# One stage for output product and feed-forward block, and a recurrent sample step spread over the chunks

## The edit

The feed-forward stage becomes a class `Ffn`, whose engine programs are called at the end of the stage that holds the output product; weight units are counted through both. Behind each output chunk ScalarE makes the upper part of that chunk of `xT`, VectorE the lower part, and each then cuts the next weight unit. The first feed-forward unit waits for lower parts one by one, and the norm's sum comes behind it. The output product waits for its own inputs chunk by chunk. In the RWKV mixer the sample's vectors are transposed within the preparation, and its state update is cut into pieces that stand in the chunk loop. Big buffers share one block of memory (`Slab`).

```diff
-STAGES = {"ffn": ffn_stage, "conv": conv_stage, "rwkv": rwkv_stage, "nsa": nsa_stage}
-PLAN = [("nsa", 0), ("ffn", 0), ("rwkv", 1), ("ffn", 1), ("conv", 2), ("ffn", 2), ("nsa", 3), ("ffn", 3)]
+STAGES = {"conv": conv_stage, "rwkv": rwkv_stage, "nsa": nsa_stage}
+PLAN = [("nsa", 0), ("rwkv", 1), ("conv", 2), ("nsa", 3)]
...
+class Ffn:
...
+    def tensor(self, pe):
...
+        pe.wait_ge(self.lin_used.sem, self.lin_used.at(KC + 1))
+        w.products(pe, acc[0][:, 0:2, :], self.h_hi, self.h_lo, 0, KC, True, True, N0, ready=self.h_ready)
+        pe.wait_ge(self.summed.sem, self.summed.at(KC - 1))
+        norm_pe(self.core, pe, acc[1][:, 2:4, :], "ffn_norm")
+        w.products(pe, acc[0][:, 2:4, :], self.h_hi, self.h_lo, 0, KC, True, True, N0 + 1)
...
+def out_pe(pe, ffn, hi, lo, n0, ready, ready_rest=0):
+
+    used = ffn.lin_used
+    with pe.Fori(0, KC // 2) as j:
+        for u in range(2):
+
             pe.wait_ge(used.sem, used.at(1 + u) + j * 2)
+            ffn.w.products(pe, ffn.acc[u], hi, lo, 0, KC, True, True, n0 + u, j, 2,
+                           ready if u == 0 else None, ready_rest)
+
+
+def out_act(act, ffn, n0):
+
+    w, used = ffn.w, ffn.lin_used
+    for c in range(KC):
+        act.wait_ge(used.sem, used.at(2 + c + 1))
+        act.activation(ffn.h_hi[:, c, :], ffn.core.xT[:, c, :], ACT.Copy, scale=ffn.gain[:, c:c + 1]
+                       ).then_inc(ffn.h_hi_ready.sem, 1)
+        w.cut_hi(act, KC, n0 + c + 2)
+
+
+def out_dve(dve, ffn, n0, bias=None):
...
         ins.then_inc(used.sem, 1)
+        dve.wait_ge(used.sem, used.at(2 + c + 1))
+        dve.wait_ge(ffn.h_hi_ready.sem, ffn.h_hi_ready.at(c + 1))
+        dve.scalar_tensor_tensor(out=ffn.h_lo[:, c, :], in0=x, scalar=ffn.gain[:, c:c + 1],
+                                 in1=ffn.h_hi[:, c, :].bitcast(F32), op0=ALU.mult, op1=ALU.subtract
+                                 ).then_inc(ffn.h_ready.sem, 1)
+        w.cut_lo(dve, KC, n0 + c + 2)
...
 in rwkv_prepare, tensor engine (r, v, k, kk, s and a in turn, s and a behind the last dot)
+            pe.wait_ge(tok_ready.sem, tok_ready.at(4))
+            pe.wait_ge(sg["exp_ready"].sem, sg["exp_ready"].at(KC))
+            turn(pe, s, pt)
+
+            pe.wait_ge(sg["norm_ready"].sem, sg["norm_ready"].at(1))
+            pe.wait_ge(b_final.sem, b_final.at(KC))
+            turn(pe, a, nsum)
...
 in rwkv_chunks, GpSimd (quarters of the state) and VectorE (halves)
+            def sample_state(i):
+
+                part = slice(S_PART * i, S_PART * (i + 1))
...
+                pool.tensor_tensor(SW[:, part], S[:, part], row(vec[:, W, :], S_PART), ALU.mult)
+                pool.tensor_tensor(vk[:], column(vec[:, V, part], S_PART), row(vec[:, K, :], S_PART), ALU.mult
+                                   ).then_inc(vk_ready.sem, 1)
+                pool.wait_ge(vk_ready.sem, vk_ready.at(i + 1))
+                pool.tensor_tensor(SW[:, part], SW[:, part], vk[:], ALU.add).then_inc(sw_ready.sem, 1)
...
+                if t < 2:
+                    sample_state(2 * t)
+                    sample_state(2 * t + 1)
...
+            def beside_solve(c):
+
+                if c == 0:
+                    prepared()
+                if c == 1:
+                    weighted(1, vec[:, KK, :])
+                if c == 2:
+                    summed(0, ys)
+                if c == 3:
+                    outputs()
+                if c == 4:
+                    removed(1)
+
+            def behind_state(c):
+
+                if c == 0:
+                    weighted(0, vec[:, KK, :])
+                    summed(0, sa)
+                if c == 1:
+                    summed(1, sa)
+                    weighted(0, wr[:, 0, :])
+                if c == 2:
+                    weighted(1, wr[:, 0, :])
+                    summed(1, ys)
+                if c == 3:
+                    removed(0)
+                    renewed(0)
+                if c == 4:
+                    renewed(1)
...
+                    beside_solve(c)
                     dve.wait_ge(*at("u", c + 1))
...
+                    behind_state(c)
```

More of the change, by code:

```diff
@@ L115, in tiles, with __init__, words, rounded @@
     return sb, ps
-def norm_pe(core, pe, ps):
-    sum_ready = core.sig("norm_sum_ready")
+class Slab:
+    def __init__(self, core, sb):
+        self.core, self.start = core, -(-core.nc.sbuf_base // 32) * 32
+        self.flat = sb("slab", [P, 2 * FC * T])
+    def words(self, first, n):
+        return self.flat[:, first:first + n]
+    def rounded(self, name, first, rows):
+        self.core.uid += 1
+        return self.core.nc.alloc_sbuf_tensor_at(f"{name}_{self.core.uid}", [P, rows, T], F32R,
+                                                 offset=self.start + 4 * first)
+def norm_pe(core, pe, ps, name="norm"):
+    sum_ready = core.sig(name + "_sum_ready")
     for a in range(2):
@@ L133, in norm_std_act, with norm_inv_dve, norm_close @@
                    scale=1.0 / D).then_inc(std_ready.sem, 1)
[L136 to L138 removed]
+def norm_inv_dve(core, dve, std, name="norm"):
+    std_ready, inv_ready = core.sig(name + "_std_ready"), core.sig(name + "_inv_ready")
     dve.wait_ge(std_ready.sem, std_ready.at(1))
     dve.reciprocal(std[:, :], std[:, :]).then_inc(inv_ready.sem, 1)
[L143 to L145 removed]
+def norm_close(core, name="norm"):
+    for n in ("_sum_ready", "_std_ready", "_inv_ready"):
+        core.sig(name + n).close(1)
 def norm_dve(core, dve, std, gain):
@@ L250, in products @@
                     pe.wait_ge(ready.sem, ready.at(k + 1))
+                if ready and ready_rest and a == 1 and k == 0:
+                    pe.wait_ge(ready.sem, ready.at(kn + ready_rest))
                 for i, (w, h) in enumerate(((self.lo, src_hi), (self.hi, src_lo), (self.hi, src_hi))):
@@ new lines, with __init__, sync, scalar @@
+class Ffn:
+    def __init__(self, core, sb, ps, layer, before, slab, name):
+        self.core, self.layer, self.before = core, layer, before
+        self.gain = core.gains[:, 2 * layer + 1, :]
+        self.h_hi, self.h_lo = sb("h_hi", [P, KC, T], F32R), sb("h_lo", [P, KC, T], F32R)
+        self.std = sb("std", [P, T])
+        self.w = SplitWeights(core, sb, name, FC // 2)
+        self.gu_r = [slab.rounded("gu_hi", 0, FC), slab.rounded("gu_lo", FC * T, FC)]
+        self.silu, self.full, self.gate = ([sb(f"{n}{u}", [P, T]) for u in range(2)] for n in ("silu", "full", "gate"))
+        self.acc = [ps(f"acc{u}", [P, 4, 512]) for u in range(2)]
+        self.h_hi_ready, self.h_ready = core.sig("ffn_h_hi_ready"), core.sig("ffn_h_lo_ready")
+        self.std_ready, self.inv_ready = core.sig("ffn_norm_std_ready"), core.sig("ffn_norm_inv_ready")
+        self.gate_ready, self.silu_ready, self.silu_scaled, self.gu_full, self.gu_hi, self.gu_done, self.add_done = (
+            core.sig("ffn_" + n) for n in ("gate_ready", "silu_ready", "silu_scaled", "gu_full", "gu_hi", "gu_done", "add_done"))
+        self.lin_used, self.summed = core.sig("lin_used"), core.sig("out_ssq_added")
+    def sync(self, sync):
+        w, w_gu, w_down, HC = self.w, self.core.io["w_gu"], self.core.io["w_down"], FC // 2
+        N0, DOWN = self.before, self.before + 2 * FC
+        for m in range(2):
+            w.load(sync, w_gu[self.layer, 0, :, m], N0 + m)
+        with sync.Fori(0, FC - 1) as j:
+            for m in range(2):
+                w.load(sync, w_gu[self.layer, bass.ds(j + 1, 1), :, m].rearrange("o p k n -> (o p) k n"), N0 + 2 + m, j, 2)
+        for m in range(2):
+            w.load(sync, w_down[self.layer, 0, :, m * HC:(m + 1) * HC], DOWN + m)
+        with sync.Fori(0, KC - 1) as j:
+            for m in range(2):
+                w.load(sync, w_down[self.layer, bass.ds(j + 1, 1), :, m * HC:(m + 1) * HC]
+                       .rearrange("o p k n -> (o p) k n"), DOWN + 2 + m, j, 2)
+    def tensor(self, pe):
+        w, acc, HC = self.w, self.acc, FC // 2
+        N0, DOWN = self.before, self.before + 2 * FC
+        gu_full, gu_done, add_done = self.gu_full, self.gu_done, self.add_done
+        pe.wait_ge(self.lin_used.sem, self.lin_used.at(KC + 1))
[3 more added lines that the diff above has]
+        w.products(pe, acc[0][:, 2:4, :], self.h_hi, self.h_lo, 0, KC, True, True, N0 + 1)
+        pe.wait_ge(self.lin_used.sem, self.lin_used.at(KC + 2))
+        w.products(pe, acc[1][:, 0:2, :], self.h_hi, self.h_lo, 0, KC, True, True, N0 + 2)
+        pe.wait_ge(self.std_ready.sem, self.std_ready.at(1))
+        w.products(pe, acc[1][:, 2:4, :], self.h_hi, self.h_lo, 0, KC, True, True, N0 + 3)
+        with pe.Fori(1, FC // 2) as j:
+            for u in range(2):
+                pe.wait_ge(gu_full.sem, gu_full.at(1 + u) + j * 2)
+                for m in range(2):
+                    w.products(pe, acc[u][:, 2 * m:2 * m + 2, :], self.h_hi, self.h_lo, 0, KC, True, True,
+                               N0 + 2 * u + m, j, 4)
+        pe.wait_ge(self.gate_ready.sem, self.gate_ready.at(FC))
+        with pe.Fori(0, KC // 2) as j:
```

(263 more changed lines are left out.)

453 lines of the change are left out of this document (150 added, 303 removed).

## The computation

```python
def step(S, inp):                      # the recurrence, one token
    r_t, w_t, k_t, v_t, kk_t, a_t = inp
    sa = jnp.einsum('bhij,bhj->bhi', S, -kk_t)
    S = S * w_t[:, :, None, :] + sa[..., None] * (kk_t * a_t)[:, :, None, :] + v_t[..., None] * k_t[:, :, None, :]
    return S, jnp.einsum('bhij,bhj->bhi', S, r_t)
...
    xp = xp + mp                       # mp, ms: the mixer's output, with its product by w_out as the last step
    xs = xs + ms
    xp = xp + swiglu(rmsnorm(xp, norms[i, 1]), ffn_w_gu[i], ffn_w_down[i])
    xs = xs + swiglu(rmsnorm(xs, norms[i, 1]), ffn_w_gu[i], ffn_w_down[i])
```

## The kernel as it stood

| what | value |
| --- | --- |
| time, median of 3 runs | 4290.0 us (4288.81 to 4298.36) |
| the profiled execution's own time | 4291.54 us |
| its span | 4289.8 us |
| TensorE matmul busy | 3791.9 us (88%) |
| VectorE busy | 1645.8 us (38%) |
| ScalarE busy | 1212.1 us (28%) |
| GpSimd busy | 903.7 us (21%) |
| mean granted TensorE clock | 0.924 of full speed |

### Profiler output for the unedited kernel

One profiled execution on the slowest core, in us unless ns is written; L12 is line 12 of the kernel. 1 busy time (PEld: TensorE's weight loads), 2 busy tenths in 40 slices (PEclk: granted clock), 3 DMA queues, 4 the chain that ended last, 5 costly groups with the idle time before them and its releaser, 6 DMA issues. The chain is left out here.

```text
span 4289.8 us, 83724 instructions
## 1 busy us (share of the span) xinstructions
PE 3791.9 (88%) x34068; PEld 3359.2 (78%) x34068; DVE 1645.8 (38%) x2510; ACT 1212.1 (28%) x2001; POOL 903.7 (21%) x753
## 2 busy tenths in 40 slices
PE   8889997799979827987999896999897999959999
PEld 7754886699978617977999865999886468749999
DVE  3677002333231274334332485432355830033332
ACT  3355111233110211223331252332233631113321
POOL 0424001133210022213331001332131430013330
PEclk9879999899989958888999997999996999979999
DMA  3310656322322110011223311223332035652222
GB/s 134 131 62 1 201 191 228 100 90 93 98 70 73 40 43 26 3 56 59 93 89 98 78 45 38 91 92 99 106 132 81 22 121 177 201 188 79 93 94 87
DMA packets 172506, 407.88 MB, mean 95 GB/s; under 512 B 38674, under 2 KB 88948, under 8 KB 171116
## 3 DMA queue, kind: packets, MB, share of 16 engines
q1 hardware_dynamic: 160692, 388.23, 27.5%
q0 software_dynamic: 4672, 10.08, 0.8%
q10 hardware_dynamic: 6912, 6.29, 0.5%
HBM read 387.89 MB, written 33.39 MB: 98 GB/s over the span
## 5 line engine op out<-in xcount | busy, mean ns | idle before, releaser
L252 PE MATMUL acc<-h_hi,ffn_w_lo 128*128 128x260 f32 x2816 | 798.0, 283 | 23.0 <-DVE ffn_w_lo L236 23.0
L252 PE MATMUL acc<-h_lo,ffn_w_hi 128*128 128x260 f32 x2816 | 800.8, 284 | 0.0
L252 PE MATMUL acc<-h_hi,ffn_w_hi 128*128 128x260 f32 x2816 | 797.4, 283 | 0.0
L231 ACT ACTIVATE ffn_w_hi<-ffn_w_raw 128x1024 fp32r<-128x1024 f32 (+1 forms) x240 | 275.1, 1146 | 1030.8 <-PE acc L252 1030.8
L252 PEld LDWEIGHTS acc<-h_hi,ffn_w_lo 128*128 128x128 f32 x2816 | 534.8, 190 | 25.6 <-DVE ffn_w_lo L236 25.6
L252 PEld LDWEIGHTS acc<-h_hi,ffn_w_hi 128*128 128x128 f32 x2816 | 533.6, 189 | 0.0
L252 PEld LDWEIGHTS acc<-h_lo,ffn_w_hi 128*128 128x128 f32 x2816 | 531.8, 189 | 0.0
L236 DVE TENSOR_TENSOR ffn_w_lo<-ffn_w_raw,ffn_w_hi 128x1024 fp32r<-128x1024 f32 (+1 forms) x240 | 347.7, 1449 | 408.2 <-ACT ffn_w_hi L231 408.2
L252 PE MATMUL acc<-gu_lo,ffn_w_hi 128*128 128x260 f32 x1408 | 398.6, 283 | 0.0
L252 PE MATMUL acc<-gu_hi,ffn_w_hi 128*128 128x260 f32 x1408 | 397.7, 282 | 0.0
L252 PE MATMUL acc<-gu_hi,ffn_w_lo 128*128 128x260 f32 x1408 | 397.2, 282 | 0.0
(11 more groups left out here) (490 smaller groups left out, 7114.4 us busy)
## 6 DMA issues: line engine op xcount, KB each, us to landing
ffn_w_raw<-in_w_gu SPq DMA_DIRECT2D x176, 512.0 KB, 3.5
proj_pages<-in_cache_kT SPq DMA_DIRECT2D x128, 384.0 KB, 3.8
pages<-in_cache_kT SPq DMA_DIRECT2D x128, 384.0 KB, 3.9
ffn_w_raw<-in_w_down SPq DMA_DIRECT2D x64, 704.0 KB, 4.0
out_win_sample<-in_cache_win SPq DMA_DIRECT2D x2, 8176.0 KB
w<-in_rwkv_rkv SPq DMA_DIRECT2D x24, 512.0 KB, 3.3
conv_w_raw<-in_conv_w SPq DMA_DIRECT2D x24, 512.0 KB, 3.4
oT<-in_nsa_w_in SPq DMA_DIRECT2D x8, 1304.0 KB, 6.3
```

The costliest lines, as they stand in the source:

```text
L231: act.activation(self.hi[u][:, 0:kn, 0:width], self.raw[u][:, 0:kn, 0:width], ACT.Copy).then_inc(self.hi_ready.sem, 1)
L252: mm = pe.matmul(out[:, a, 0:HALF], w[u][:, k, :], h[:, k0 + k, cols], start=(first and k == 0 and i == 0), stop=(last and k == kn - 1 and ...
```

## Timing with the edit

Run time went down by 2.7%.

The changed kernel takes 4173.56 us (median of 4 runs, 4168.0 to 4183.18), the kernel before 4289.41 us beside it (4282.84 to 4298.36): a ratio of 0.9731, with a 95% interval of 0.9704 to 0.9758, or 116 us less.

A forecast was written before the change was run, and what follows sets the result against it. The prediction took the kernel to be bound by TensorE idle at stage borders during short serial pieces. Gains of 54, 42 and 10 us sum to 106 of 4290 us, giving 4184 us, 8 times in 10 between 4162 and 4212 us.

The forecast's parts named there:

- The sample step: RWKV mixer, ahead of the chunks: transposes moved into the preparation, state work into chunk gaps, against 66.4 us; net 54 us.
- The step that carried it: RWKV chunk loop: most 2.2 us state pieces fit VectorE's idle gaps, 3.03 us before U and 4.45 us before R.
- The terms that were to be given back: Preparation and chunks: 4 us for last transposes, copies, spill; 8 us where VectorE meets GpSimd or pieces overrun a gap.
- The borders: Start of four feed-forward blocks: parts behind each output chunk save about 9 us each, plus 1.5 us of lower clock: 42 us.
- The clock: Behind each feed-forward border: the lower clock no longer follows, 1.5 us, counted within the 42 us.
- The inputs chunk by chunk: Four output products: taking inputs chunk by chunk hides part of waits such as 15.0 us for z_lo; 10 us estimated.
- both terms: Output products and feed-forward borders: 10 us from inputs taken chunk by chunk and 42 us from the borders.
- The way to a slower end: Output-chunk chain outlasts TensorE by 2 us in 32 chunks (64 us), state work exposed (55 us): about 4303 us; slower 0.02.

## Looking back

### Why the prediction was right

The forecast was 4184 us with a range of 4162 to 4212 us; the changed kernel took 4173.56 us, 116 us under the 4289.41 us of the kernel before.

**The main cause** is TensorE's idle time in two kinds of places, in equal shares. In the kernel before, the samples' recurrent step kept it from the chunks for 66.4 us, and each of four borders between an output product and a feed-forward block took 11.2 to 11.3 us, of which it was idle for 8.9 to 9.9 us. The spread sample step put alone into the kernel before gave 57.8 us (4229.77 against 4287.61 us); what is left, 56.2 us, is that of the output products and borders, and the profiles of the two kernels put 55.7 us there.

**The sample step (54 us forecast, 57.8 us measured).** The step that carried it, that pieces of 2.2 us fit into the gaps in which VectorE waits for TensorE in a chunk, held: a piece took 2.28 us, and TensorE's idle time in the chunks stayed at 29.6 us, against 29.0 us. With the same pieces run ahead of the chunk loop the kernel took 50.6 us more (4224.18 us), and TensorE waited 51.5 us for them in one piece. The terms that were to be given back were mis-sized both ways: 4 us were forecast for transposes, copies and spill behind the preparation, and it was 6 us (66.4 us of the old step less the 60.2 us by which the chunks start earlier); 8 us were forecast for VectorE and GpSimd in each other's way or a pair of pieces that overruns its gap, and only one wait of 1.5 us came of it. They do get in each other's way. In the first chunk two VectorE products of 64 elements took 1.79 and 1.93 us beside GpSimd (POOL), and a third 0.21 us:

```profile
1597.51 1.79 DVE L1465 TENSOR_TENSOR wr<-vec 128x64 f32<-128x64 f32 x1
1599.22 1.93 DVE L1466 TENSOR_TENSOR wr<-vec 128x64 f32<-128x64 f32 x1
1601.08 0.21 DVE L1467 TENSOR_TENSOR wr<-vec 128x64 f32<-128x64 f32 x1
```

GpSimd's instructions beside them:

```profile
1596.86 2.36 POOL L1287 TENSOR_TENSOR SW<-slab,vec 128x1024 f32<-128x1024 f32 x1
1599.17 1.91 POOL L1288 TENSOR_TENSOR slab<-vec 128x1024 f32<-128x1024 f32 x1
```

The Trainium skill's page "SBUF — State Buffer", section "SBUF: two separate sides", states that VectorE instructions with two SBUF inputs and GpSimd instructions that read SBUF share a pair of ports under an exclusive lock. The trace agrees: each of the two ends within 0.1 us of a GpSimd instruction's end (at 1599.22 and 1601.08 us).

**The borders (42 us forecast).** The two profiles show TensorE busy for all of an 11 us stretch that held 2.02 us of work before. The forecast read 2.02 and 3.09 us of work in two borders as mostly the norm; in the first that holds (1.76 us), in the second the norm is 1.11 us, and the rest belongs to the products on either side. The size was right all the same: TensorE was idle for 37.4 us in the four borders of the kernel before, against 9 us forecast for each, and in the changed kernel the first matmul of the block starts 0.12 us behind the last of the output product in all four. The forecast put the gain down to parts made behind each output chunk, and took the joined stage for granted. Each is half of it: with the parts made behind the last chunk, in the same stage, the kernel took 27.1 us more; with a barrier put back and the parts left early, 25.8 us more.

**The clock.** The forecast allowed 1.5 us for each border at the lower clock. In the kernel before, the granted clock stayed at 0.50 for 2.9 to 4.1 us behind the four borders, and matmuls started 0.22 us apart there and 0.12 us apart behind it:

```profile
846.12 0.42 PE L252 MATMUL acc<-h_lo,ffn_w_hi 128*128 128x260 f32 x1
846.34 0.42 PE L252 MATMUL acc<-h_hi,ffn_w_hi 128*128 128x260 f32 x1
...
848.94 0.28 PE L252 MATMUL acc<-h_hi,ffn_w_hi 128*128 128x260 f32 x1
849.06 0.28 PE L252 MATMUL acc<-h_hi,ffn_w_lo 128*128 128x260 f32 x1
```

Over 13.5 us in all that is a loss of about 6 us, an estimate, the 1.5 us a border that were forecast. The changed kernel's borders have no gap and are granted 1.00. Its feed-forward blocks still came out at most 0.5 us shorter in the first two layers: the norm's matmuls (1.76 us in the first border) now stand in the block, which by its size accounts for the rest. The Trainium skill's page "TensorE: Matmul & The Clock Gate", section "What's actually happening", says that the throttled state is the default and that activity releases it; the trace agrees in that order: idle, 0.42 us a matmul, then 0.28 us.

**The inputs chunk by chunk (10 us forecast).** The RWKV output product's 15.0 us wait became six waits of 7.7 us in total, and the waits of all four output products went from 47.0 to 31.3 us. Output products and borders together gave 55.7 us, against the 52 us of both terms. The stretches from the last matmul of an output product to the first of the block got shorter by 44.6 us of this, which leaves 11 us for the inputs. No run takes this part alone away, so its share rests on the traces.

**The way to a slower end** did not come about. Behind an output chunk the add, the two parts and the weight cut end 4.6 us after TensorE has done the chunk (in the trace of the kernel with the barrier put back the last chunk ends at 829.31 us, the cut at 833.95), under the 6 us that a chunk takes. Nor did the state work stay exposed in the chunks, where TensorE's idle time is the same.

**What is left:** the profiled executions differ by 108.3 us, the medians by 116 us. The profiled execution of the changed kernel is the slowest of its four runs, 9.6 us above their median, and the granted clock goes with it: 0.930 at 4183.18 us and 0.934 at 4168.0 us. So a few us between medians and single traces, such as 57.8 and 52.0 us for the sample step, are within what executions of one kernel differ by.

### What to carry to other kernels

At a border between two dense products, look at what TensorE waits for between the last matmul of one and the first of the next: making the elementwise parts chunk by chunk and taking out the barrier behind them each closed half of it here, and only both together closed it. A short serial step with its own stage can be cut into pieces no longer than the gaps in which its engine waits for TensorE elsewhere. Count such a gain by TensorE's idle time rather than by the stage's length, since the length moves with the clock.

### What was not expected of the hardware

The same chunk stage, with the same instructions, took 267.6, 279.7, 280.7 and 285.8 us in four executions, at mean granted clocks of 0.92, 0.89, 0.88 and 0.86, with 27.1 to 29.8 us of idle TensorE in each. Of the 18.2 us between the shortest and the longest, TensorE's idle time is 2.5 us; the length goes with the level of the clock far more than with the waits. What moved the clock is open. So 18 us between single executions of this stage tell nothing of a change.

GpSimd's own instructions got longer as well: with the state work run ahead of the chunk loop, one on a quarter of the state took 2.34 us where it began ahead of VectorE's half (1561.31 us), and 4.28 us where the half was under way (1563.72 us), ending 2.2 us after it. So two engines that share work on one state came close to working in turn.
